# Reordering small ScalarE and VectorE pieces at two seams between matmul stages of a two-block transformer kernel

**Profile.** One profiled execution on the slowest core, in us unless ns is written; L12 is line 12 of the kernel. 1 busy time (PEld: TensorE's weight loads), 2 busy tenths in 40 slices (PEclk: granted clock), 3 DMA queues, 4 the chain that ended last, 5 costly groups with the idle time before them and its releaser, 6 DMA issues.

```text
span 2478.8 us, 29936 instructions
## 1 busy us (share of the span) xinstructions
PE 2453.5 (99%) x11289; PEld 2035.5 (82%) x11289; DVE 1616.1 (65%) x2011; ACT 1306.2 (53%) x1628; POOL 49.5 (2%) x96
## 2 busy tenths in 40 slices
PE   9999999999999999999999999999999999999998
PEld 7888888888888888888888778877888888888887
DVE  6455544665788989889777687565565555655444
ACT  6446555445555555556455554564554554544443
POOL 1000110000000000000003000000000000000000
PEclk9999999999999999999999999999999999999999
DMA  7655545556666666656656445565566566666654
GB/s 232 195 172 160 174 151 166 196 189 197 194 195 204 194 199 201 195 186 211 203 202 202 136 143 170 153 194 179 177 192 189 170 196 186 176 195 204 194 189 159
DMA packets 239565, 459.82 MB, mean 186 GB/s; under 512 B 16614, under 2 KB 18832, under 8 KB 239072
## 3 DMA queue, kind: packets, MB, share of 16 engines
q1 hardware_dynamic: 237744, 452.65, 58.9%
q0 software_dynamic: 1680, 5.69, 0.7%
q10 hardware_dynamic: 32, 0.01, 0.0%
HBM read 456.19 MB, written 2.10 MB: 185 GB/s over the span
## 4 chain that ended last, share of the span: by engine, by line
PE 96%; DVE 1%; ACT 1%; issue 1%; DMA 0%; SPq 0%; DVEq 0%; ACTq 0%
PE acc L654 20%; PE acc L656 20%; PE acc L655 20%; PE acc L953 7%; PE acc L955 7%; PE acc L954 7%; PE mis L953 2%; PE mis L954 2%; PE mis L955 1%; PE acc L675 1%; PE acc L674 1%; PE acc L673 1%; PE mis L627 1%; PE mis L1208 1%; PE mis L752 1%
## 5 line engine op out<-in xcount | busy, mean ns | idle before, releaser
L1841 DVE TENSOR_TENSOR lo<-raw,hi 128x1024 fp32r<-128x1024 f32 (+1 forms) x609 | 736.1, 1220 | 592.4 <-ACT hi L1246 589.3
L1246 ACT ACTIVATE hi<-raw 128x1024 fp32r<-128x1024 f32 (+1 forms) x609 | 631.3, 1054 | 484.6 <-PE acc L656 431.5
L654 PE MATMUL acc<-hi,xb_hi 128*128 128x512 f32 x1248 | 492.9, 395 | 4.2 <-DVE lo L1841 4.2
L656 PE MATMUL acc<-hi,xb_lo 128*128 128x512 f32 x1248 | 487.0, 390 | 0.0
L655 PE MATMUL acc<-lo,xb_hi 128*128 128x512 f32 x1248 | 486.4, 390 | 0.0
L1506 ACT ACTIVATE wf<-wf_raw 128x1024 fp32r<-128x1024 f32 x248 | 260.5, 1059 | 296.5 <-DVE wf_raw L2198 105.0
L2210 DVE TENSOR_TENSOR wf<-wf_raw,wf 128x1024 fp32r<-128x1024 f32 x248 | 292.8, 1220 | 34.6 <-ACT wf L1506 33.2
L654 PEld LDWEIGHTS acc<-hi,xb_hi 128*128 128x128 f32 x1248 | 234.7, 188 | 57.3 <-DVE lo L1841 9.4
L654 PE MATMUL acc<-hi,xa_hi 128*128 128x512 f32 (+1 forms) x704 | 274.9, 391 | 4.0 <-DVE lo L1841 2.4
L656 PEld LDWEIGHTS acc<-hi,xb_lo 128*128 128x128 f32 x1248 | 234.5, 188 | 49.4
L655 PEld LDWEIGHTS acc<-lo,xb_hi 128*128 128x128 f32 x1248 | 234.9, 188 | 47.5
(11 more groups left out here) (463 smaller groups left out, 3156.4 us busy)
## 6 DMA issues: line engine op xcount, KB each, us to landing
raw<-in_w_in SPq DMA_DIRECT2D x216, 512.0 KB, 4.1
raw<-in_w_ffn_in SPq DMA_DIRECT2D x176, 512.0 KB, 4.3
wf_raw<-in_w_down SPq DMA_DIRECT2D x88, 512.0 KB, 3.7
raw<-in_w_ffn_out SPq DMA_DIRECT2D x88, 512.0 KB, 4.7
wf_raw<-in_w_gate SPq DMA_DIRECT2D x80, 512.0 KB, 3.8
wf_raw<-in_w_up SPq DMA_DIRECT2D x80, 512.0 KB, 4.2
raw<-in_w_out SPq DMA_DIRECT2D x32, 512.0 KB, 4.1
raw<-in_w_o SPq DMA_DIRECT2D x32, 512.0 KB, 4.4
```

Of the source, the lines that this page charges most:

```text
L654: nc.tensor.matmul(o, xh, wh, start=kb == 0, stop=False)
L656: last = nc.tensor.matmul(o, xl, wh, start=False, stop=kb == k - 1)
L1246: nc.scalar.activation(hi[:, slot, :, 0:width], raw[:, slot, :, 0:width], ACT.Copy)\
L1841: V.tensor_tensor(lo[:, slot, :, 0:width], raw[:, slot, :, 0:width], hi[:, slot, :, 0:width].bitcast(F32), ALU.subtract).then_inc(lo_ready, 1)
```

**Starting point.**

| what | value |
|---|---|
| time, median of 3 runs | 2479.83 us (2478.96 to 2480.57) |
| the profiled execution's own time | 2480.57 us |
| span of the profiled execution | 2478.8 us, 29936 instructions |
| TensorE matmul (PE) busy | 2453.5 us, 99% |
| weight load (PEld) busy | 2035.5 us, 82% |
| VectorE (DVE) busy | 1616.1 us, 65% |
| ScalarE (ACT) busy | 1306.2 us, 53% |
| GpSimd (POOL) busy | 49.5 us, 2% |
| chain of work that ended last | PE 96%, DVE 1%, ACT 1%, issue 1% |
| window 1060 to 1110 us (last ffn pair to `d0`) | PE busy 49.94, DVE 42.36, ACT 29.86 |
| window 1300 to 1350 us (`d1` to `in2a`) | PE busy 50.00, DVE 40.21, ACT 32.02 |
| granted TensorE clock in both windows | 1.00 |

**Reference program.**

```python
def first_block(x, ...):
    ...
        hn = rmsnorm(h, ffn_norm[l])
        h = h + (jax.nn.silu(hn @ w_gate[l]) * (hn @ w_up[l])) @ w_down[l]
    return rmsnorm(h, final_norm)

def token_mixer(h, w_in, ...):
    B, S, _ = h.shape
    proj = h @ w_in
    ...
```

**Change tried.** It alters only the order of pieces within each engine's list; no piece is added or dropped.

- ScalarE, behind the last ffn pair: the three first weight chunks of `d0` are rounded before the two ff blocks (`ff_split_hi`), not after them.
- TensorE, `in2a`: strip 2 is transposed ahead of chunk 1, not of chunk 2.
- ScalarE, `in2a`: the wait for free ring slots stands ahead of `x2_hi` of strips 0 and 1; strip 2 and its squares go ahead of chunk 3, strip 3 and its squares ahead of chunk 4, the root ahead of chunk 6.
- VectorE, `in2a`: both strips 0 and 1 ahead of `finish(d1)`; `new_strip(d1, 0)` ahead of `finish_up`, `new_strip(d1, 1)` ahead of chunk 3; strip 2 ahead of chunk 4, strip 3 ahead of chunk 5, the norm ahead of chunk 6.

```diff
--- before.py
+++ after.py
@@ -1065,7 +1065,7 @@
             n0, t0, _, per = PH["in2a"]
             pe.wait_ge(tile_sum, 4 * len(run_b) - 2)
             tile(Count(n0), 0, KD, xb, tiles_of(t0), t0 % 2, sides=i3,
-                 hook={2: lambda: turn(i3 + 2, strip(2), 0), 3: lambda: turn(i3 + 3, strip(3), 1)})
+                 hook={1: lambda: turn(i3 + 2, strip(2), 0), 3: lambda: turn(i3 + 3, strip(3), 1)})
             pe.wait_ge(tile_sum, 4 * len(run_b))
             tile(Count(n0), per, KD, xb, tiles_of(t0 + 1), (t0 + 1) % 2)
 
@@ -1584,10 +1584,10 @@
 
                 p1_copy(p)
                 after = run_b[p.no + 1]
+                first_chunks(after)
                 if after is d0:
                     ff_split_hi(0)
                     ff_split_hi(1)
-                first_chunks(after)
                 ff_copy(p.i - 1)
                 f_hi_of(after, 1, 1)
                 f_hi_of(after, 2, 0)
@@ -1616,18 +1616,18 @@
             n0, t0, _, per = PH["in2a"]
             n = Count(n0)
             for c in range(2 * per):
+                if c < RING:
+                    act.wait_ge(f_used, last_in(2 + (n0 + c) % RING // 2))
                 if c == 2:
                     x2_hi(0, 0)
                     x2_hi(1, 1)
-                if c < RING:
-                    act.wait_ge(f_used, last_in(2 + (n0 + c) % RING // 2))
+                if c == 3:
+                    x2_hi(2, 0)
+                    strip_squares(2)
                 if c == 4:
-                    x2_hi(2, 0)
+                    x2_hi(3, 1)
+                    strip_squares(3)
                 if c == 6:
-                    x2_hi(3, 1)
-                    strip_squares(2)
-                if c == 7:
-                    strip_squares(3)
                     root(3, rs_f)
                 for t in range(TT):
                     if c == per + 1 + t:
@@ -2377,19 +2377,19 @@
             for c in range(2 * per):
                 if c == 2:
                     x2_lo(0, 0)
+                    x2_lo(1, 1)
                     finish(d1)
-                    x2_lo(1, 1)
+                    new_strip(d1, 0)
                     finish_up(d1)
                 if c < RING:
                     dve.wait_ge(f_used, last_in(4 + (n0 + c) % RING // 2))
                 if c == 3:
-                    new_strip(d1, 0)
+                    new_strip(d1, 1)
                 if c == 4:
-                    new_strip(d1, 1)
                     x2_lo(2, 0)
+                if c == 5:
+                    x2_lo(3, 1)
                 if c == 6:
-                    x2_lo(3, 1)
-                if c == 7:
                     norm4(3, ss_f4, ss_f, rs_f, SQ["f"])
                 for t in range(TT):
                     if c == per + t:
```

**Outcome.** New time over old: 1.0059, so slower.

| | before | after |
|---|---|---|
| time, median | 2479.68 us (2478.96 to 2480.57, 4 runs) | 2495.09 us (2492.3 to 2495.38, 4 runs) |
| ratio, 95% interval | | 1.0059 [1.0042, 1.0077] |
| span of the profiled execution | 2478.8 us | 2491.5 us (its own time 2493.18) |
| mean granted TensorE clock over the span | 0.999 | 0.997 (0.996 to 0.998 in the others) |
| PE / DVE / ACT busy | 2453.5 / 1616.1 / 1306.2 us | 2458.5 / 1616.1 / 1306.7 us |

The change made the kernel slower by 15.4 us (2495.09 - 2479.68), more than the 9.0 us that were forecast and outside the range. VectorE and ScalarE are busy for as long as before; TensorE is busy 5 us longer with the same 11289 matmuls.

A forecast was written before the change was run, and what follows sets the result against it. TensorE was taken to bound both seams, so any delay past its need adds to the end: 2.7 + 3.5 + 2.3 + 0.5 = 9.0 us slower, 2488.8 us, 8 in 10 between 2484.5 and 2492.0.

The forecast's parts named there:

- First seam: Before `d0`: ScalarE rounds the two ff blocks after three weight chunks, so VectorE's sums reach TensorE late; cost 2.7 us.
- Second seam: In `in2a`: ScalarE's ring-slot wait delays rounding strips 0 and 1, and VectorE does both before the sums; cost 3.5 us.
- Third, before chunk 4: In `in2a`: rounding strip 3 and its squares precedes chunk 4's rounding, 5.0 us against TensorE's 2.72; cost 2.3 us.
- 0.5 us for the later root and norm pieces: In `in2a`: the later root and normalising pieces come close behind TensorE; an allowance of 0.5 us.

**Why the prediction had the direction right and the size wrong.**

The main cause of the 15.4 us is that ScalarE's roundings were moved behind events that come late, in a place where TensorE had no idle time. That opened three gaps in TensorE's work, of 2.82, 3.55 and 2.60 us, 8.97 us together, and TensorE's clock fell to its lower level behind some of them, which is the other part: 4.5 us in the profiled execution (2493.18 us), and by their times about 2 us more in three of the four others, an estimate.

The steps one by one:

- **First seam (forecast 2.7 us, by its own times 1081.8 less 1079.17, 2.6; gap measured 2.82): right.** The ff roundings waited for the third weight chunk, which its transfer delivered at 1074.25; VectorE idled 4.90 us, and the sums that free the accumulators came 2.7 us after TensorE needed them. With only this reordering the kernel took 4.75 us more than the kernel before.
- **Second seam (forecast 3.5, gap measured 3.55): right.** The wait for ring slots, put ahead of strips 0 and 1, held their rounding back until TensorE had finished the half chunk before. With this wait alone put back in the changed kernel, the gap closed and the time fell from 15.4 to 7.1 us over the kernel before. Of these 8.3 us, 3.55 are the gap and 2.9 the slow stretch behind it; the rest is of the size of the slow stretch at the first seam, 1.55 us, which the profile of that kernel does not have. VectorE's new order gave no gap there without the moved wait; it made the late strips cost more, since with the old order and the moved wait the gap was 1.99 us.
- **Third, before chunk 4 (forecast 2.3, gap measured 2.60): right but for 0.3 us.** Strip 3 and its squares stood ahead of the chunk's rounding: ScalarE idled 2.56 us for strip 3's transposes, rounded it from 1334.73 and came to the chunk at 1337.40. With ScalarE's strips 2 and 3 rounded later again, this gap was gone; the trace, not a run of its own, points to strip 3.
- **0.5 us for the later root and norm pieces: wrong.** Nothing came: the waits of TensorE on `lo` in the whole span, without the new one, are 7.7 us (10.1 less 2.4) against 7.6 before.
- **The missing term, on which the size failed: every gap was priced at its own length.** The forecast took whatever a piece is delayed past TensorE's need as what is added to the end, and nothing more. Its sum of 9.0 us matches the gaps, 8.97. But behind the first gap TensorE ran its matmuls at 0.427 us from start to start instead of 0.227, for 3 us, and behind the second for more than 5 us: 1.55 + 2.92 = 4.5 us in the profiled execution. With the first two gaps filled by matmuls that nobody reads, while the useful work started as late as in the changed kernel, both slow stretches were gone and the time fell to 11.4 us over the kernel before. This shows that idleness, not transfers or data, brings the clock down. One profile could owe that to chance, as the clock also stayed up behind some open gaps; but in the eight profiles all ten falls ahead of TensorE's last matmul begin within a gap of 2.0 to 3.6 us or at most 1.5 us behind one (18 such gaps in all), and none begins at the five filled places.

The accounts for the profiled execution, with the n-th matmul of the changed kernel set against the n-th of the kernel before: TensorE is 0.3 us late ahead of the first seam, 4.6 us between the seams, 11.2 us behind the second, 13.9 us behind the third gap. Then it gains 1.4 us, because the kernel before had a slow stretch of about 1.6 us behind an old wait of 2.0 us that this execution did not have (a later wait takes 0.2 us back): 12.7 us at the end, as the spans differ. The kernel before had that stretch in the very trace the prediction was made from (granted clock 0.70 from 1395 to 1400 us, matmuls of 0.63 us), so the term could have been priced: about 1.6 us for a fall, with three new gaps. I had looked at the clock only as a mean over 50 us at each seam, where nothing stood still.

What the clock does behind a given gap is not fixed. The 2.8 us gap at the first seam brought it down in two profiled executions and not in two others; a gap of 2.0 us brought it down when only the ring wait was moved; the 2.0 us wait that every one of these kernels has did so in four of the eight profiles, that of the kernel before among them and that of the changed kernel not; the 2.6 us gap before chunk 4 did so once in three. The 3.55 us gap did so both times. How often each gap does so over many executions, and with it how the median of 15.4 us splits beyond the 9.0 us of gaps, stays open; only one execution of each kernel is profiled. An estimate from the times: 23 executions of the kernel before fall into 12 from 2479.03 to 2480.05 us and 11 from 2480.47 to 2482.17, about one slow stretch apart, and the profiled one, 2480.57 us with its slow stretch, is like the upper ones. So the lower ones may be those without it; the changed kernel's profiled execution would then be about 14 us over them, and one more slow stretch of 1.5 us gives 15.5, near the 15.4 of the medians.

The Trainium skill, "TensorE: Matmul & The Clock Gate", section "What's actually happening", says that TensorE's clock is either 1.2 or 2.4 GHz, that the low one is the default, and that activity releases it. The traces agree: they show no granted clock but 0.50 and 1.00 and mixtures of them over a window, and in the kernel before it falls once more behind the last matmul, started at 2470.89 us, to a mean of 0.59 from 2475.00 to 2478.70. The same page, "Wait — 56ns, not 53.3ns?", gives 426.7 ns from start to start for 512 columns at the low level, which is the 0.427 us here, and about 216 ns at the high one, where these fp32r matmuls, each with a weight load of its own, measured 227 ns; the sums here use the measured one.

**What to carry to other kernels.**

Where TensorE is at work without a break, a piece on another engine may only be moved as far as its consumer's slack, and a wait placed ahead of unrelated pieces delays them all: write down for each moved piece when its input comes, and follow it through the next engine to the matmul that needs it. Price a gap in TensorE of the size seen here (2.0 to 3.6 us) at its length plus a share of a fall of the clock, 1.5 to 3 us each here and present in some executions only. Look for the granted clock right behind the gaps that the kernel already has before pricing new ones.

**What the runs showed of the hardware that was not expected.**

- A gap of only 2.0 us was enough in some executions to bring the granted clock to 0.50; with only the ring wait moved the fall came 0.4 us after TensorE had started again, and behind the 2.6 us gap of the kernel with two gaps filled more than 1 us after (matmuls of 0.39 us first, then 0.63).
- Matmuls that do nothing useful made the changed kernel faster, though not as fast as the kernel before: 22 more of them took the time from 15.4 to 11.4 us over the kernel before. Its five executions lay within 0.3 us, those of the changed kernel within 3.1 us (2492.3 to 2495.38); that is not a rule, as with all three gaps filled five executions lay within 2.2 us.
- TensorE's busy time does not show a slow clock: it was 2.00 of 2.00 us at either level. The count of matmuls in the window does, 6 against 10 or 11.
